# Full-array steps of TensorE placed beside the key panels of a streamed decoder block

## The chip, the cores and the metric

One Trainium2 chip, all eight NeuronCores, one program. The input of 256 tokens is cut into four chunks of 64; two cores share a chunk, and each of the two gives one half of the 2048 output columns. The cores exchange nothing: each computes the mixers of its chunk in full. The time is the device time of the slowest core in microseconds; of several runs the median is given. Below, PE is TensorE, ACT is ScalarE, DVE is VectorE, POOL is GpSimd, and SP is the queue that issues the transfers.

## The reference, cut to what matters

```python
h = rmsnorm(x, norm1_g)                       # 16 meta tokens + 256 tokens, width 2048
zq, zk, zv, zr, zlr, zcq, zckv, zkr, za, zb = split(h @ w_in)
y_a = gla_branch(zq, zk, zv, zr, zlr, ...) @ w_branch_a     # gated linear attention, 4 heads
y_b = mla_branch(zcq, zckv, zkr, ...) @ w_branch_b          # latent attention, 16 heads, rotary part, QK norm
x = x + (sigmoid(za) * y_a + sigmoid(zb) * y_b) @ w_out
g, u = split(rmsnorm(x, norm2_g) @ w_gate_up)
x = x + (silu(g) * u) @ w_down                # float32 throughout
```

## The kernel before

**The stream.** Every weight is read once from HBM, in an order written out by hand (`ORDER`, made by `stream_order`). A panel is 1 MiB (128 partitions of 2048 floats); the eight `UK` panels are half of that. SP issues one transfer per panel into a ring of `RAW = 7` buffers (`raw`), and it may issue panel p only when PE is done with panel p - 7 (semaphore `used`). So PE sets when transfers start, and the transfers set when PE may go on.

**Two kinds of panels.** An *own* panel (`own_panel`, its matmuls on L1106) multiplies the 64 tokens of the core. A stationary operand of 64 columns fills half of the array, so two matmuls run side by side, one on each column half, four such matmuls in a panel; the trace names this form 128\*64, and the order lists them as `64x512`. This text calls it the **half form**. A *key* panel (`keys_panel`: `LK`, `C`, `K`, `UK`) multiplies up to 272 positions; its stationary operand is the weight, 128 columns wide, in the **full form** (128\*128). For precision it is split in two parts: ACT copies the panel to `whi` (the high part, L543), DVE subtracts to get `wlo` (the low part, L848), and PE runs L1085, L1086 on the first and L1090 on the second. There is one `whi`; ACT writes it in the place that `split_to` has in ACT's own hand-written order.

**The program of PE.** The `K` panels come in eight groups of one key panel and three own panels; position P_KB + 4i is `K` i. Then come 6 `UQ`, 8 `ZB` and 8 `ZA` own panels, then eight groups of one `UK` panel and two `V` own panels, then `ZA` 8 to 15, and the rest of the own panels (`WA`, `UV`, `WB`, `WO`, `GU`, `DN`).

**The small steps.** Between the panels PE does short steps, nearly all in the full form:

- `turn` (L1119): after a block of own panels is copied out of PSUM to `zs`, eight matmuls against `fold` add its halves and turn it round.
- `latent_sums` (L1200), `query_latent_sums` (L1206), `gla_weights` (L1222), `latents_turned` (L1231): sums for norms, weights of the linear attention, transposes.
- `inputs_mixed` (L1273 to L1276): 14 matmuls each, eight times, beside `UQ`, `ZB` and `ZA`.
- `query_norms` (L1296 full, L1299 in 64\*64 tiles), `key_norms` (L1332, L1333), `gla_norms` (L1342).
- `scores` (L1351 in the full form, then L1353, two matmuls in a 64-column form), once for each of eight pairs of heads. DVE scales the result and finds the row bound (L1008, L1011), and ACT takes the exponential (`softmax`, L738).

Where each step stands is given by constants (`LAT_SUMS`, `WEIGHTS`, `TURN_R`, `SCORED`, ...) or by a condition on the panel number. ACT and DVE use the same constants to decide which panel they split first. In the order before, a step follows the own panel of its position, often with further own panels behind it.

Of the kernel before, what the change touches and what calls it, by code (L numbers as in the profile page):

```python
# [40 lines left out]
T = 64  # L41
HALVES = 2
S = META + SEQ
# [12 lines left out]
PAIRS = HEADS // 2  # L56
# [42 lines left out]
AT = {panel: p for p, panel in enumerate(ORDER)}  # L99
# [6 lines left out]
P_Q, P_KB, P_UQ = (AT[name, 0] for name in ("Q", "K", "UQ"))  # L106
# [16 lines left out]

LOGITS = [AT["Q", 3], AT["Q", 4], AT["Q", 6], AT["R", 0]]

LAT_SUMS, CQ_SUMS = P_KB + 5, P_KB + 17

WEIGHTS = [P_KB + 10, P_KB + 19, P_KB + 26, AT["UQ", 1]]
LATENTS = [P_KB + 14, P_KB + 22, P_KB + 30]

TURN_R, TURN_CQ, TURN_R1 = P_KB + 9, P_KB + 13, P_KB + 25


MIXED = [P_WA + 2 + 3 * m // 2 for m in range(8)]

SCORED = [P_KV + 5 + 3 * i for i in range(4)] + [P_ZA1 + i for i in range(4)]

TURNED = [P_ZA1 + 2 + i for i in range(8)]

# [7 lines left out]
TURN, KEYS, MISC = 4, 5, 7  # L147
# [8 lines left out]
def build(nc, x_keys, x_own, lk, uk, last_panel, panels, w2, gains, consts, out):  # L156
    ctx = ExitStack()
    with ctx:
        named = {}

        def s(name):
            if name not in named:
                named[name] = ctx.enter_context(nc.semaphore(name))
            return named[name]
# [35 lines left out]
        krope = put("krope", [P, S])  # L200
# [325 lines left out]
        def _(act):  # L526
# [23 lines left out]
            def evac(n, scale=None, late=2, banks=2):  # L550
                split_to(END[n] + late)
                act.wait_ge(used, END[n] + 1)
                if n:
                    act.wait_ge(s("turned"), n)
                o = zs[:, 0:512 * banks].rearrange("p (b c) -> p b c", b=banks)
                A(o, psum[:, 2 * (n % 2):2 * (n % 2) + banks, :], ACT.Copy,  # L556
                  **({} if scale is None else {"scale": scale[:, :]})).then_inc(s("evac"), 1)
# [6 lines left out]
            def gate(n, dst, late=4):  # L564
                A(dst, block_of(n, late), ACT.Copy).then_inc(s("taken"), 1)
# [70 lines left out]
            def gla_weights(h):  # L636
                split_to(WEIGHTS[h] + 2)
                act.wait_ge(s("a_in"), h + 1)
                c = slice(h * T, (h + 1) * T)
                A(at[:, :, c], tiles(psum[:, MISC, 0:2 * T]), ACT.Copy)  # L640
                for rows in (LAST_0, LAST_1):
                    last = A(at_last[rows, c], psum[LAST_0, MISC, 2 * T:3 * T], ACT.Copy)
                last.then_inc(s("a_out"), 1)

            def latents_turned(j):
                split_to(LATENTS[j] + 2)
                act.wait_ge(s("ckv_turned"), j + 1)
                if j < 2:
                    A(ckvt[:, j, :], psum[:, MISC, :], ACT.Copy).then_inc(s("ckvt_out"), 1)
                else:  # L650
                    A(ckvt_last[LAST_0, :], psum[LAST_0, MISC, :], ACT.Copy)
                    A(ckvt_last[LAST_2, :], psum[LAST_0, MISC, :], ACT.Copy).then_inc(s("ckvt_out"), 1)
# [5 lines left out]
                A(x_last_hi[32:64, :], xs[32:64, 2, i * 1024:(i + 1) * 1024], ACT.Copy).then_inc(s("x_last_hi"), 1)  # L658

            gate(B_R, sr[:, 0:8, :], TURN_R + 2 - END[B_R])  # L660
            evac(B_CQ, r1d, banks=1)
            gla_weights(0)

            c = block_of(B_CQ, TURN_CQ + 2 - END[B_CQ])[:, 0:LT, :]
            A(cq[:, :, :], c, ACT.Copy)
            A(cqsq[:, :, :], c, ACT.Square).then_inc(s("taken"), 1)
            latents_turned(0)
            last_keys(0)
            split_to(CQ_SUMS + 2)
            act.wait_ge(s("cq_sums"), 1)  # L670
            rstd(rcq[:, :], psum[:, MISC, 0:T], LORA).then_inc(s("rcq_done"), 1)
            gla_weights(1)
            evac(B_R1, r1d)
            latents_turned(1)
            split_to(P_KB + 25)
            last_keys(1)
            gate(B_R1, sr[:, 8:16, :], TURN_R1 + 2 - END[B_R1])
# [394 lines left out]
        def _(pe):  # L1072
# [38 lines left out]
            def turn(n, cols=8):  # L1111

                pe.wait_ge(s("evac"), n + 1)
                if n > B_GU:
                    pe.wait_ge(s("a_done"), n - B_GU)
                elif n:
                    pe.wait_ge(s("taken"), n)
                for t in range(cols):
                    last = M(psum[:, TURN, t * T:(t + 1) * T], zs[:, t * P:(t + 1) * P], fold[:, :], start=True, stop=True)  # L1119
                last.then_inc(s("turned"), 1)  # L1120
# [113 lines left out]
            for i in range(8):  # L1234
                if i == 0:
                    pe.wait_ge(s("lat_out"), 2)
                elif i % 2 == 0:
                    pe.wait_ge(s("k_out"), i // 2)
                keys_panel(AT["K", i], 8 * (i % 2), 8, 256, i % 2 == 0, i % 2 == 1)
                for p in range(AT["K", i] + 1, AT["K", i] + 4):  # L1240
                    name, j = ORDER[p]
                    own_panel(name, j, of_h, 4 if name == "CQ" else 2)
                    if p == LAT_SUMS:
                        latent_sums()
                    if p == CQ_SUMS:
                        query_latent_sums()
                    if p in WEIGHTS:
                        gla_weights(WEIGHTS.index(p))
                    if p in LATENTS:
                        latents_turned(LATENTS.index(p))  # L1250
                    if p == TURN_R:
                        turn(B_R)
                    if p == TURN_CQ:
                        turn(B_CQ, LT)
                    if p == TURN_R1:
                        turn(B_R1)
# [23 lines left out]
            for j in range(6):  # L1280
                own_panel("UQ", j, lambda k, c: cq[:, k, :])
                if j == 1:
                    turn(B_ZB)
                    gla_weights(3)
                if j == 3:
                    turn(B_UQ)
                if j == 5:
                    turn(B_UQ + 1)
                if j == 4:
                    inputs_mixed(0)  # L1290

            def query_norms():
                pe.wait_ge(s("am_done"), GLA_HEADS)
# [8 lines left out]
            for j in range(8):  # L1302
                own_panel("ZB", 8 + j, of_h)
                if j == 1:
                    turn(B_UQ + 2)
                if j % 2 == 0:
                    inputs_mixed(1 + j // 2)
                if j == 4:
                    pe.wait_ge(s("taken"), B_UQ + 3)
                    pe.wait_ge(s("rot2_in"), 16)  # L1310
                    M(psum[:, TURN, :], rot2[:, :], qrg[:, :, :].rearrange("p k t -> p (k t)"), start=True,
                      stop=True).then_inc(s("q_rot"), 1)
                if j == 5:
                    query_norms()

            for j in range(8):
                own_panel("ZA", j, of_h)
                if j % 2 == 0 and j < 6:
                    inputs_mixed(5 + j // 2)
                if j == 1:  # L1320
                    pe.wait_ge(s("qrope_done"), 1)
                    turn(B_ZB1)

            def key_norms(j):
                pe.wait_ge(s("ksq_done"), j + 1)
# [17 lines left out]
                                 stop=v == VT - 1)  # L1343
                last.then_inc(s("o_sums"), 1)

            def scores(i):
                pe.wait_ge(s("kn_out"), PAIRS if SCORE_BANKS[i] >= KEYS else i + 1)
                if i >= 6:
                    pe.wait_ge(s("s_out"), i - 1)
                o = psum[:, SCORE_BANKS[i], 0:S]  # L1350
                M(o, qrope[:, i, :], krope[:, :], start=True, stop=False)  # L1351
                for h in range(2):
                    last = M(o[h * T:(h + 1) * T, :], qt[:, 2 * i + h, :], kn[:, 2 * i + h, :], start=False, stop=True)  # L1353
                last.then_inc(s("scores"), 1)

            for i in range(PAIRS):
                if i:
                    pe.wait_ge(s("kn_out"), i)
                keys_panel(AT["UK", i], 0, LT, 2 * NOPE, True, True)
                for b in range(2):  # L1360
                    j = 2 * i + b
                    if j == 8:
                        pe.wait_ge(s("s_out"), 2)
                    own_panel("V", j, lambda k, c: u[:, k, 2 * (j // 8) + c, :])
                    if b == 0 and i:
                        key_norms(i - 1)
                    if j == 0:
                        turn(B_ZA)
                    if j == 8:
                        pe.wait_ge(s("s_out"), 3)  # L1370
                        turn(B_V)
                    if j == 11:
                        gla_norms(0)
                    if AT["V", j] in SCORED:
                        scores(SCORED.index(AT["V", j]))

            def probabilities_turned(i):
                pe.wait_ge(s("p_done"), i + 1)
# [9 lines left out]
            for j in range(8):  # L1388
                own_panel("ZA", 8 + j, of_h)
                if j == 1:  # L1390
                    key_norms(PAIRS - 1)
                    pe.wait_ge(s("ro_done"), 1)
                    turn(B_V + 1)
                if j < 4:
                    scores(4 + j)
                if j == 4:
                    gla_norms(1)
                if j >= 2:
                    probabilities_turned(j - 2)
# [216 lines left out]
```

## Time and profile before

| | |
|---|---|
| median of 3 runs (lowest, highest) | 874.14 us (873.8, 897.8) |
| the profiled execution | 872.77 us |
| its span on the slowest core (core 6) | 871.0 us; the other cores 863.1 to 869.1 us |
| bytes read by one core | 277.09 MB |

The profiled execution is 1.4 us below the median, and its span is 1.8 us shorter than its own time, which is what lies around the span. All rows below are of core 6.

### The profile page before, as it was taken

How to read it: one execution, taken by the hardware profiler on the slowest of the kernel's cores; microseconds unless marked ns; L12 is line 12 of the kernel's file. 1: busy time of each engine (PE TensorE's matmuls, PEld its weight loads, DVE VectorE, ACT ScalarE, POOL GpSimd, SP SyncE). 2: the span in 40 equal slices, each digit the busy share in tenths (PEclk: the TensorE clock that was granted, in tenths of full speed). 3: DMA queues.
4: the chain of work that ended last, by engine and by line, in shares of the span. 5: the costliest groups of instructions: out<-in, count | busy, mean ns of one | idle time of the engine just before them, and what ended most of it. 6: DMA issues, size and time to landing. Idle time of an engine off the chain costs nothing.

```text
span 871.0 us, 9043 instructions; the slowest of 8 cores (863.1 to 871.0 us)
## 1 busy us (share of the span) xinstructions
PE 726.1 (83%) x3948; PEld 359.5 (41%) x3948; DVE 111.4 (13%) x166; ACT 168.2 (19%) x274; POOL 111.9 (13%) x117
## 2 busy tenths in 40 slices
PE   3999999999999999999976668767666676776676
PEld 1677657665555565344622124222212222221231
DVE  0545431310101331200000000000000000000000
ACT  1545131343223443431100000100000000000000
POOL 2036200025001456400000000000000000000000
PEclk9999999999999999999999999999999999999999
DMA  8998899999979989999999999999999999999994
GB/s 226 318 333 296 268 328 327 307 307 320 348 275 283 318 281 325 329 342 336 336 333 339 339 338 329 337 341 337 340 331 340 337 339 330 339 337 339 326 342 168
DMA packets 40919, 277.94 MB, mean 319 GB/s; under 512 B 4960, under 2 KB 5728, under 8 KB 8208
## 3 DMA queue, kind: packets, MB, share of 16 engines
q1 hardware_dynamic: 40880, 277.37, 95.5%
q8 instruction: 31, 0.51, 0.2%
q14 instruction: 8, 0.07, 0.0%
HBM read 277.09 MB, written 0.26 MB: 318 GB/s over the span
## 4 chain that ended last, share of the span: by engine, by line
PE 55%; DMA 44%; SPq 0%; issue 0%; DVEq 0%; DVE 0%
DMA raw<-in_panels 43%; PE psum L1106 27%; PE psum L1119 5%; PE psum L1085 4%; PE psum L1090 4%; PE psum L1086 4%; DMA xs<-in_keys 2%; PE psum L1134 1%; PE psum L1443 1%; PE psum L1273 1%; PE psum L1222 1%; PE psum L1412 1%; PE psum L1351 1%; PE psum L1353 1%; PE psum L1153 1%; PE psum L1274 0%
## 5 line engine op out<-in xcount | busy, mean ns | idle before, releaser
L1106 PE MATMUL psum<-raw,xg 128*64 128x512 f32 x704 | 173.4, 614 | 82.2 <-DMA raw<-in_panels 80.9
L1106 PEld LDWEIGHTS psum<-raw,xg 128*64 128x64 f32 x704 | 45.3, 138 | 200.6 <-DMA raw<-in_panels 121.4
L1106 PE MATMUL psum<-raw,h_own 128*64 128x512 f32 x480 | 118.1, 622 | 10.4 <-DMA raw<-in_panels 10.4
L1119 PEld LDWEIGHTS psum<-fold,zs 128*128 128x128 f32 x504 | 58.8, 191 | 21.1 <-issue 21.0
L1119 PE MATMUL psum<-fold,zs 128*128 128x64 f32 x504 | 62.6, 277 | 0.0
L1106 PE MATMUL psum<-raw,a 128*64 128x512 f32 x168 | 41.9, 619 | 19.5 <-DMA raw<-in_panels 19.5
L1106 PEld LDWEIGHTS psum<-raw,h_own 128*64 128x64 f32 x480 | 31.2, 139 | 61.1 <-issue 57.7
L848 DVE TENSOR_TENSOR wlo<-raw,whi 128x2048 fp32r<-128x2048 f32 (+2 forms) x21 | 41.7, 1984 | 115.0 <-ACT whi L543 114.9
L1085 PE MATMUL psum<-h_hi,whi 128*128 128x272 f32 (+1 forms) x208 | 53.8, 294 | 0.0
L1086 PE MATMUL psum<-h_lo,whi 128*128 128x272 f32 (+1 forms) x208 | 52.5, 287 | 0.0
L556 ACT ACTIVATE zs<-psum,r2d 128x1024 f32<-128x1024 f32 x11 | 12.3, 1114 | 174.4 <-PE psum L1106 174.4
L1106 PE MATMUL psum<-raw,sa 128*64 128x512 f32 x128 | 32.4, 632 | 13.3 <-DMA raw<-in_panels 13.3
L1085 PEld LDWEIGHTS psum<-h_hi,whi 128*128 128x128 f32 (+1 forms) x208 | 38.4, 185 | 8.9 <-issue 7.2
L1062 DVE TENSOR_TENSOR a<-psum,sg 128x256 f32<-128x256 f32 x11 | 4.7, 425 | 276.7 <-ACT sg L826 276.7
L1106 PE MATMUL psum<-raw,om 128*64 128x512 f32 x128 | 30.3, 602 | 11.2 <-DMA raw<-in_panels 10.5
L1086 PEld LDWEIGHTS psum<-h_lo,whi 128*128 128x128 f32 (+1 forms) x208 | 38.5, 185 | 0.0
L543 ACT ACTIVATE whi<-raw 128x2048 fp32r<-128x2048 f32 (+2 forms) x21 | 32.5, 1549 | 10.8 <-PE psum L1090 10.8
L556 ACT ACTIVATE zs<-psum 128x1024 f32<-128x1024 f32 x13 | 13.3, 1025 | 98.9 <-PE psum L1106 94.4
L1106 PEld LDWEIGHTS psum<-raw,a 128*64 128x64 f32 x168 | 11.5, 137 | 47.3 <-DMA raw<-in_panels 31.0
L1106 PE MATMUL psum<-raw,u 128*64 128x512 f32 x128 | 31.0, 605 | 0.0
L1106 PE MATMUL psum<-raw,og 128*64 128x512 f32 x128 | 29.9, 601 | 0.0
L1090 PE MATMUL psum<-h_hi,wlo 128*128 128x272 f32 (+1 forms) x208 | 28.2, 287 | 0.0
(226 smaller groups left out, 669.6 us busy)
## 6 DMA issues: line engine op xcount, KB each, us to landing
raw<-in_panels SPq DMA_DIRECT2D x255, 1024.0 KB, 18.1
raw<-in_uk SPq DMA_DIRECT2D x8, 512.0 KB, 6.9
xs<-in_keys SPq DMA_DIRECT2D x4, 512.0 KB, 15.8
raw<-in_end SPq DMA_DIRECT2D x4, 256.0 KB, 10.9
raw<-in_lk SPq DMA_DIRECT2D x1, 640.0 KB, 21.2
x<-in_own SPq DMA_DIRECT2D x1, 512.0 KB, 5.6
xs<-in_keys SPq DMA_DIRECT2D x2, 128.0 KB, 18.9
out<-ys SPq DMA_DIRECT2D x2, 128.0 KB, 2.3
```

The costliest lines, as they stand in the source:

```text
L543: A(high_of(p), raw[p % RAW][:, 0:width(p)], ACT.Copy).then_inc(hi_done, 1)
L556: A(o, psum[:, 2 * (n % 2):2 * (n % 2) + banks, :], ACT.Copy, **({} if scale is None else {"scale": scale[:, :]})).then_inc(s("evac"), 1)
L848: V.tensor_tensor(wlo[p % RAW][:, 0:n], raw[p % RAW][:, 0:n], high_of(p).bitcast(F32), ALU.subtract).then_inc(lo_done, 1)
L1085: M(o, w, rhs_hi[:, k0 + k, :], start=start and k == 0, stop=False)
L1086: M(o, w, rhs_lo[:, k0 + k, :], start=False, stop=False)
L1090: last = M(psum[0:step, KEYS + c, 0:S], lo[:, k, c * step:(c + 1) * step], rhs_hi[:, k0 + k, :], start=False, stop=stop and k == nk - 1)
L1106: last = M(psum[d * T:(d + 1) * T, 2 * (n % 2) + c, :], stationary(nk * (j - first) + k + d, c), w[:, k + d, c * 512:(c + 1) * 512], start ...
L1119: last = M(psum[:, TURN, t * T:(t + 1) * T], zs[:, t * P:(t + 1) * P], fold[:, :], start=True, stop=True)
L1134: last = TR(psum[:, TURNED_X[f % 4], k0:k0 + n], xs[0:n, j, f * P:(f + 1) * P], ident[0:n, 0:n])
L1153: last = M(psum[:, b, 0:S], w2s[ROPE:LK, t * P:(t + 1) * P], lr[ROPE:LK, :], start=True, stop=True)
L1222: last = M(psum[0:n, MISC, j * T:(j + 1) * T], ke[:, 2 * h + d, k0:k0 + n], qd[:, 2 * h + d, :], start=d == 0, stop=d == 1)
L1273: M(o, x, at_hi[:, :, t, :], start=t == 0, stop=False)
```

## The change

Nothing is added to or taken from the arithmetic. The full-form steps are put directly before or directly behind a key panel, or two of them are put together, so that own panels stand in longer unbroken runs. The diff, cut to its core:

```diff
-LAT_SUMS, CQ_SUMS = P_KB + 5, P_KB + 17
-WEIGHTS = [P_KB + 10, P_KB + 19, P_KB + 26, AT["UQ", 1]]
-LATENTS = [P_KB + 14, P_KB + 22, P_KB + 30]
-TURN_R, TURN_CQ, TURN_R1 = P_KB + 9, P_KB + 13, P_KB + 25
+LAT_SUMS, CQ_SUMS = P_KB + 7, P_KB + 15
+WEIGHTS = [P_KB + 8, P_KB + 16, P_KB + 24, AT["UQ", 1]]
+LATENTS = [P_KB + 11, P_KB + 19, P_KB + 27]
+TURN_R, TURN_CQ, TURN_R1 = P_KB + 7, P_KB + 12, P_KB + 23
...
-SCORED = [P_KV + 5 + 3 * i for i in range(4)] + [P_ZA1 + i for i in range(4)]
+SCORED = [P_KV + 6 + 3 * i for i in range(4)] + [P_ZA1 + i for i in (1, 1, 3, 3)]
...
             gate(B_R, sr[:, 0:8, :], TURN_R + 2 - END[B_R])
+            gla_weights(0)
             evac(B_CQ, r1d, banks=1)
-            gla_weights(0)
+            latents_turned(0)
...
-                for p in range(AT["K", i] + 1, AT["K", i] + 4):
+                for p in range(AT["K", i], AT["K", i] + 4):
                     name, j = ORDER[p]
-                    own_panel(name, j, of_h, 4 if name == "CQ" else 2)
+                    if name != "K":
+                        own_panel(name, j, of_h, 4 if name == "CQ" else 2)
...
                 own_panel("ZB", 8 + j, of_h)
                 if j == 1:
+                    inputs_mixed(1)
                     turn(B_UQ + 2)
-                if j % 2 == 0:
-                    inputs_mixed(1 + j // 2)
                 if j == 4:
+                    inputs_mixed(2)
+                    inputs_mixed(3)
...
-                if j == 5:
+                if j == 6:
                     query_norms()
+                    inputs_mixed(4)
...
                 keys_panel(AT["UK", i], 0, LT, 2 * NOPE, True, True)
-                for b in range(2):
-                    j = 2 * i + b
+                if 2 <= i < 6:
+                    scores(i - 2, i - 1)
+                for j in (2 * i, 2 * i + 1):
...
-                    if b == 0 and i:
-                        key_norms(i - 1)
...
-                    if AT["V", j] in SCORED:
-                        scores(SCORED.index(AT["V", j]))
+                if i:
+                    key_norms(i - 1)
```

`scores` now takes a range of pairs and issues the full-form matmul of each before the two small ones of each; beside `ZA` 9 and `ZA` 11 it does two pairs at once. `inputs_mixed` 0 stands behind `UQ` 5, and 5 to 7 behind `ZA` 1, 1 and 3. No transfer is moved, and the order of the panels is the same.

PE's order in the third `K` group (`K` 2 with `CQ` 2, `CQ` 3 and `R` 8), before. It begins with the last matmuls that `K` 2 has, which are the full form, and each row `64x512 x4` is one own panel:

```order
L1090 MATMUL psum<-h_hi,wlo_60 128x272 x16
L1106 MATMUL psum<-raw_54,h_own 64x512 x4
L1119 MATMUL psum<-fold,zs 128x64 x8
L1106 MATMUL psum<-raw_55,h_own 64x512 x4
L1222 MATMUL psum<-qd,ke 128x64 x4
L1222 MATMUL psum<-qd,ke 16x64 x2
L1106 MATMUL psum<-raw_49,h_own 64x512 x4
L1085 MATMUL psum<-h_hi,whi 128x272
```

The same place now:

```order
L1090 MATMUL psum<-h_hi,wlo_60 128x272 x16
L1222 MATMUL psum<-qd,ke 128x64 x4
L1222 MATMUL psum<-qd,ke 16x64 x2
L1106 MATMUL psum<-raw_54,h_own 64x512 x4
L1106 MATMUL psum<-raw_55,h_own 64x512 x4
L1106 MATMUL psum<-raw_49,h_own 64x512 x4
L1231 MATMUL psum<-ident,lat 128x128 x4
L1085 MATMUL psum<-h_hi,whi 128x272
```

The turn has gone ahead of `K` 2, the gate weights have moved up against it, and a transpose of latents has come from the next group; the three own panels stand in one run.

PE's order in the third `UK` group (`UK` 2 with `V` 4 and `V` 5), before. L1332 and L1333 are the key norms, L1351 and L1353 a pair of scores:

```order
L1090 MATMUL psum<-ckv_hi,wlo_56 128x272 x8
L1106 MATMUL psum<-raw_50,u 64x512 x4
L1332 MATMUL psum<-ksq_hi,ones_r 128x272
L1333 MATMUL psum<-ksq_lo,ones_r 128x272
L1332 MATMUL psum<-ksq_hi,ones_r 128x272
L1333 MATMUL psum<-ksq_lo,ones_r 128x272
L1106 MATMUL psum<-raw_51,u 64x512 x4
L1351 MATMUL psum<-krope,qrope 128x272
L1353 MATMUL psum<-kn,qt 64x272 x2
```

The same group now:

```order
L1090 MATMUL psum<-ckv_hi,wlo_56 128x272 x8
L1355 MATMUL psum<-krope,qrope 128x272
L1358 MATMUL psum<-kn,qt 64x272 x2
L1106 MATMUL psum<-raw_50,u 64x512 x4
L1106 MATMUL psum<-raw_51,u 64x512 x4
L1336 MATMUL psum<-ksq_hi,ones_r 128x272
L1337 MATMUL psum<-ksq_lo,ones_r 128x272
L1336 MATMUL psum<-ksq_hi,ones_r 128x272
L1337 MATMUL psum<-ksq_lo,ones_r 128x272
L1085 MATMUL psum<-ckv_hi,whi 128x272
```

The scores stand behind the key panel with their full-form matmul first, and the key norms stand before the next key panel.

## Rows read from the trace of the kernel before

**Rows 1.** The page: DMA share in slices of 21.8 us; the queue of panels.

```profile
DMA  8998899999979989999999999999999999999994
...
q1 hardware_dynamic: 40880, 277.37, 95.5%
```

**Rows 2.** Stretches of the span: us, busy times, granted clock, DMA share, GB/s.

```profile
65.00:200.00 135.00, 135.00 (x851) 90.29 (x851) 45.86 (x55) 45.63 (x62) 25.77 (x23) 1.00 0.92 305
200.00:240.00 40.00, 40.00 (x262) 24.13 (x256) 3.11 (x6) 10.92 (x21) 13.77 (x18) 1.00 1.00 338
240.00:345.00 105.00, 105.00 (x604) 60.21 (x604) 20.51 (x30) 35.65 (x66) 38.73 (x31) 0.98 0.89 296
345.00:424.00 79.00, 79.00 (x488) 41.44 (x486) 8.30 (x22) 23.89 (x50) 16.01 (x23) 1.00 1.00 334
424.00:860.00 436.00, 310.98 (x1468) 109.72 (x1464) 10.21 (x19) 25.63 (x33) 3.09 (x2) 0.98 0.99 336
```

**Rows 3.** The chain in time, its first wait for a panel: start, us, what.

```profile
424.26 16.76 DMA raw<-in_panels
```

**Rows 4.** Transfers issued in 150:200, then in 420:460: count, KB, us to landing.

```profile
raw<-in_panels SPq DMA_DIRECT2D x17, 1024.0 KB, 8.6
...
raw<-in_panels SPq DMA_DIRECT2D x15, 1024.0 KB, 18.8
```

**Rows 5.** The chain in the seventh and eighth K groups: start, us, what.

```profile
178.23 1.93 PE psum L1119 x16
...
183.39 1.87 PE psum L1106 x8
185.25 0.32 PE psum L1085
185.58 0.13 PE psum L1086
...
191.46 3.58 PE psum L1106 x16
```

**Rows 6.** Weight loads there: start, us, line, form, idle before and what ended it.

```profile
181.00 0.14 PEld L1106 LDWEIGHTS psum<-raw,h_own 128*64 128x64 f32 x2 [0.28 <-issue]
181.95 1.26 PEld L1222 LDWEIGHTS psum<-qd,ke 128*128 128x128 f32 x12 [0.81 <-issue]
```

**Rows 7.** The chain in ZA 8 to 10, where full-form steps touch each other.

```profile
345.98 1.73 PE psum L1119 x16
347.71 0.51 PE psum L1351 x2
348.23 0.61 PE psum L1353 x4
348.84 1.72 PE psum L1106 x8
350.55 0.66 PE psum L1351 x2
```

**Rows 8.** DVE, then ACT, in two rounds of the UK loop.

```profile
296.45 0.50 DVE L1008 SCALAR_TENSOR_TENSOR sc_a<-psum,rq,rk 128x272 f32<-128x272 f32 x1 [1.70 <-PE psum L1353]
296.98 1.31 DVE L1011 CUSTOM_DVE_ANT_0 sc_a<-sc_a,mask 128x272 f32<-128x272 f32 x1
...
300.75 0.52 ACT L738 ACTIVATE sc_a<-sc_a,nb 128x272 f32<-128x272 f32 x1
...
301.25 1.05 ACT L543 ACTIVATE whi<-raw 128x1024 fp32r<-128x1024 f32 x1
```

**Rows 9.** ACT's split of a K panel.

```profile
182.63 1.89 ACT L543 ACTIVATE whi<-raw 128x2048 fp32r<-128x2048 f32 x1
```

**Rows 10.** The chain after the query norms: start, us, what.

```profile
240.68 3.02 PE psum L1106 x8
243.70 0.51 PE psum L1273
```

**Rows 11.** The stretch 240 to 243 us, columns as in the stretches above.

```profile
240.00:243.00 3.00, 3.00 (x18) 1.15 (x18) 0.00 (x0) 0.39 (x2) 0.00 (x0) 0.71 0.92 388
```

More of the change, by code:

```diff
@@ L666, in _ @@
             A(cqsq[:, :, :], c, ACT.Square).then_inc(s("taken"), 1)
-            latents_turned(0)
             last_keys(0)
@@ L672, in _ @@
             gla_weights(1)
+            latents_turned(1)
             evac(B_R1, r1d)
-            latents_turned(1)
             split_to(P_KB + 25)
@@ L1287, in _ @@
                 if j == 5:
+                    inputs_mixed(0)
                     turn(B_UQ + 1)
-                if j == 4:
-                    inputs_mixed(0)
             def query_norms():
@@ L1312, in _ @@
                       stop=True).then_inc(s("q_rot"), 1)
-                if j == 5:
+                if j == 6:
                     query_norms()
+                    inputs_mixed(4)
             for j in range(8):
                 own_panel("ZA", j, of_h)
-                if j % 2 == 0 and j < 6:
-                    inputs_mixed(5 + j // 2)
                 if j == 1:
+                    inputs_mixed(5)
                     pe.wait_ge(s("qrope_done"), 1)
                     turn(B_ZB1)
+                    inputs_mixed(6)
+                if j == 3:
+                    inputs_mixed(7)
             def key_norms(j):
@@ L1344, in gla_norms, with scores @@
                 last.then_inc(s("o_sums"), 1)
[L1346 to L1354, printed above, removed]
+            def scores(first, end):
+                for i in range(first, end):
+                    pe.wait_ge(s("kn_out"), PAIRS if SCORE_BANKS[i] >= KEYS else i + 1)
+                    if i >= 6:
+                        pe.wait_ge(s("s_out"), i - 1)
+                    M(psum[:, SCORE_BANKS[i], 0:S], qrope[:, i, :], krope[:, :], start=True, stop=False)
+                for i in range(first, end):
+                    for h in range(2):
+                        last = M(psum[h * T:(h + 1) * T, SCORE_BANKS[i], 0:S], qt[:, 2 * i + h, :], kn[:, 2 * i + h, :],
+                                 start=False, stop=True)
+                    last.then_inc(s("scores"), 1)
             for i in range(PAIRS):
@@ L1364, in _ @@
                     own_panel("V", j, lambda k, c: u[:, k, 2 * (j // 8) + c, :])
-                    if b == 0 and i:
-                        key_norms(i - 1)
[L1367 to L1373, printed above, removed]
-                    if AT["V", j] in SCORED:
-                        scores(SCORED.index(AT["V", j]))
+                if i:
+                    key_norms(i - 1)
+                if i == 0:
+                    turn(B_ZA)
+                if i == 4:
+                    pe.wait_ge(s("s_out"), 3)
+                    turn(B_V)
+                if i == 5:
+                    gla_norms(0)
             def probabilities_turned(i):
@@ L1393, in _ @@
                     turn(B_V + 1)
-                if j < 4:
-                    scores(4 + j)
+                if j in (1, 3):
+                    scores(3 + j, 5 + j)
                 if j == 4:
```

## Prediction

> **What bounds the kernel now.** Read the transfers first. The queue of panels took 95.5% of the span, and the row of DMA shares in the page has nines nearly throughout [rows 1]. That could close the matter: a kernel that waits for memory gains nothing from an order of matmuls. But the share is a mean, so cut the span into stretches. From 424 us on the cores draw 336 GB/s at a share of 0.99; from 345 to 424 us it is 334 at 1.00. That is the full rate here. Between 65 and 200 us it is 305 GB/s at 0.92, and between 240 and 345 us 296 at 0.89; only the 40 us between them reach 338 [rows 2]. So in 240 of the first 345 us something else holds the transfers back.
>
> What it is, the chain of waits tells. Once the inputs have come it is PE's work without a gap; the first piece that is a wait for a panel begins at 424.26 us [rows 3]. SP may send a panel only when PE is done with the one seven places ahead. The time from issue to landing says how near the ring is to empty: a median of 8.6 us in the K stretch, 18.8 us where memory binds [rows 4]. At 305 GB/s a panel of 1.049 MB takes 3.4 us, and six panels lie between the release of a buffer and its next use: 20 us, of which landing takes 8.6. That leaves 12 us in hand. **PE binds up to about 345 us; memory binds after.** A microsecond that PE saves before that point lets every later transfer start a microsecond sooner; one that it saves after it is worth nothing.
>
> **What the change touches: a price per change of form.** The arithmetic is the same. What differs is how often PE passes between the half form and the full form, so look for a price of passing. In the chain, two own panels in a row take 3.58 us, one alone behind a full-form step 1.87; the second of two is thus worth 1.71, and the first pays 0.16 [rows 5]. One that follows the second kind of score matmul, itself of 64 columns, takes 1.72, without the payment [rows 7]. On the other side, the first matmul of a key panel behind an own panel takes 0.32 us, the next 0.13: 0.19 to 0.20 paid [rows 5]. The turn takes 1.93 us behind an own panel [rows 5] and 1.73 behind key norms [rows 7], again 0.20. The first score matmul takes 0.66 behind a panel and 0.51 behind a turn, 0.15 [rows 7]. The weight loads show what is paid: inside an own panel the loader rests 0.28 us between pairs, and ahead of the first full-form load 0.81 us with nothing named that it waits for [rows 6]. It does not run ahead of the last half-form matmuls.
>
> So one step taken out from between own panels and put against a full-form neighbour saves a way in and a way out, 0.16 + 0.20 = 0.36 us, or 0.31 if it is a score.
>
> The Trainium skill, TensorE: Matmul & The Clock Gate, section Step-by-step: what each phase is for, says that the emptying of one matmul overlaps the filling of the next, so that a run of matmuls costs its columns alone. By that rule the order is free and the sum below would be zero, which is the second rival. The Trainium skill, TensorEngine Tiling (Array Packing), section Key Properties, says "Mode switching requires drain". The trace agrees with the second at these seams (0.32 us against 0.13) and with the first inside a run.
>
> **How many.** Counting the changes of form in PE's order gives 214 before and 158 after, so 28 round trips fewer. By place: 10 in the K groups, 5 among `UQ`, `ZB` and `ZA` 0 to 7, 12 in the UK groups, 1 beside `ZA` 8 to 11. (In the first UK group the turn goes; each of the next ones loses the trip round the key norms, and four also the one round the scores.) The query norms keep their 16 changes; they only stand one panel later. The last trip lies behind 345 us, where the rate is already full, and counts nothing. Of the other 27, 4 are scores.
>
> **The sum.** 27 ways out at 0.16 us = 4.3; 23 ways in at 0.20 = 4.6; 4 at 0.15 = 0.6. Together 9.5 us of PE time, all of it where the chain is PE.
>
> Can the transfers follow? Between 65 and 345 us they bring 135 x 305 + 40 x 338 + 105 x 296, which is 85.8 MB, a mean of 306 GB/s [rows 2]. In 270.5 us instead of 280 that is 317, under the 336 that they can do. They lie closest to their limit in the 40 us in the middle, but what PE gains there only uses up part of the 12 us in hand, and the slower UK groups give it back. At the end of the UK loop the passage to the memory-bound part is gradual, so I take off 0.6 us for the last two or three trips. **Gain 8.9 us.** Profiled time 872.8 - 8.9 = 863.9 us; the median of the runs shown stands 1.4 higher, so **865.2 us**, 1.0% less. That is far under the 2% that a measurement of this kernel can tell from no change.
>
> **The edits that cost nothing, and what covers them.** A full-form step moved toward a key panel must find its operands ready, or PE stands, and behind it the key panel and its release of a buffer.
>
> - K groups. `turn(B_R)` comes two own panels behind the end of its block, 3.4 us. ACT has to be done with a split by then, 1.89 us [rows 9], which it can begin as soon as the key panel before is done, one own panel earlier, and with the copy of the block. `latents_turned(0)` comes three own panels, 5.1 us, behind the weights whose small copies and masking it waits for. A split of the next key panel still fits in those 5.1 us. I take zero; if one cover failed, it would be about 1 us in one group.
> - `inputs_mixed` 2 and 3 stand back to back. They use two different banks, and the copies they wait for belong to calls two places back. Zero.
> - The UK loop is the tight one. In rounds 2 to 5 ACT copies the next high part behind the softmax, in its queue, and the softmax now waits for scores that PE computes just behind the key panel instead of a round earlier. Add it up from the end of the key panel: scores 0.51 + 0.61 [rows 7], DVE 0.50 + 1.31 and the read of the bound, some 1.9, softmax 0.52 and its read, then the copy 1.05 [rows 8]: 4.7 us. PE meanwhile has scores 1.12, two own panels 3.43, key norms (four matmuls at 0.13 and the way in) 0.7: 5.2 us. Half a microsecond in hand, in four rounds. I take zero.
> - The clock. Behind the query norms, eight times a full-form matmul with one column and two small ones, the granted clock falls: a mean of 0.71 in the 3 us from 240 [rows 11], a mix of the 2.4 and the 1.2 GHz level. The own panel takes 3.02 us in place of 1.87 and the next matmul 0.51 in place of 0.32 [rows 10]; with its successors about 1.6 us. The query norms stay, so the loss should too; it could be anything from nothing to 3 us, which goes into the range.
>
> **The rivals.**
>
> *The transfers absorb part of it* (0.16). For: the share is 0.89 to 0.92 even where PE binds [rows 2], so idle time is only 0.08 x 135 + 0.11 x 105 = 22 us, and no row shows a rate between 306 and 334 GB/s held for long. The three own panels now release three buffers in a burst with a long gap behind. Against: the 12 us in hand. If half is lost: 872.8 - 4.7 + 1.4 = 869.5 us. The Trainium skill, Perfetto Trace Analysis, section Identifying the Most-Contended Engine, says to improve the busiest engine, here the transfers by the share; by it alone this change would do nothing, and the stretches speak against that.
>
> *The order costs nothing by itself* (0.08). The seams might be a feature of how ends are modelled, or be paid in another place. Against: turn and scores show both prices for the same instruction [rows 5, 7]. Then the time is that of before, 874.1 us.
>
> *Slower* (0.06): the UK rounds turn into waits. Place: the key panel of rounds 3 to 6 waits for its high part behind the softmax. It decides from the point where the chain of 4.7 us grows past 5.2 us, and it eats the whole gain at 5.2 + 9.5 / 4 = 7.6 us. At 8.2 us it would cost four times 3.0 = 12 us, a time of 874.1 - 8.9 + 12 = 877.2 us. For: this queue had a round of slack and now has half a microsecond; DVE steps stretch when GpSimd runs. Against: 1.31 us is already a stretched one.
>
> *The forecast, the trips saved and PE binding* (0.66); the remaining 0.04 is for a larger gain, for example if the clock no longer falls.
>
> **How the numbers follow.** The forecast case alone gives 863.5 to 867. Its bounds: a full 9.5 us and the clock loss gone is 11.1 us, 863.0; I go to 862 for the prices that are rounded. Upward the range takes in the partly absorbed case and goes to 871. That leaves out the no-gain and the slower case and a little below, under 2 in 10. Faster by over 2% needs 17.5 us, almost twice what the 27 trips are worth: 0.02. Slower by over 2% needs waits of 26 us: 0.03. Within 2%: 0.95.
>
> **What the profile after would show.** Own panels in runs of three in the K groups at 1.87 + 1.71 + 1.71; turns at 1.73 where they stand beside another full-form step; the K stretch about 3.6 us shorter, `UQ` to `ZA` about 1.8, the UK stretch about 4; the first wait for a panel in the chain some 9 us before 424, or earlier in the program; 317 GB/s in place of 306 between 65 us and the end of the UK loop; no wait of PE for ACT's high part. I am wrong if such waits stand in the UK loop, if the share is 1.00 there at less than 330 GB/s, or if matmuls at the new seams between two full-form steps of different operands take more than 0.13 us.

## The result and the profile after

| | before | after |
|---|---|---|
| median of 6 runs each (lowest, highest) | 885.31 us (873.63, 897.8) | 866.84 us (863.54, 887.66) |
| mean of the undisturbed runs | 873.9 us (3 runs) | 865.7 us (4 runs) |
| the profiled execution | 872.77 us | 865.9 us |
| its span on the slowest core | 871.0 us (core 6) | 864.1 us (core 1) |
| mean of its eight cores | 866.3 us | 860.9 us |

The ratio of after to before is **0.9905, with a 95% interval of 0.988 to 0.993**: 8.3 us less, between 6 and 10.5. Three of the six runs of before (896 us and more) and two of the six of after (887 us and more) fell in a slower state of the chip; they are why the two medians lie 18.5 us apart, and the ratio and the means of undisturbed runs leave them out. The forecast was 865.2 us, 1.0% less.

The same rows of after. First the page, which answers [rows 1]: the DMA share in slices of 21.6 us, and the queue of panels.

```profile
DMA  8999899999979999999999999999999999999994
...
q1 hardware_dynamic: 40880, 277.37, 96.7%
```

Then the stretches, with the columns of [rows 2], on core 1 of after:

```profile
65.00:200.00 135.00, 135.00 (x880) 93.64 (x878) 44.74 (x56) 46.64 (x64) 24.95 (x23) 1.00 0.95 313
200.00:240.00 40.00, 40.00 (x254) 25.49 (x250) 2.98 (x6) 9.97 (x19) 13.74 (x18) 0.95 1.00 337
240.00:345.00 105.00, 104.90 (x625) 62.70 (x625) 19.52 (x35) 39.37 (x74) 38.15 (x35) 0.99 0.96 314
345.00:424.00 79.00, 78.31 (x491) 41.88 (x489) 7.05 (x15) 22.31 (x43) 10.77 (x18) 1.00 1.00 332
424.00:860.00 436.00, 307.79 (x1436) 106.93 (x1432) 10.22 (x20) 24.21 (x32) 3.09 (x2) 0.98 0.98 330
```

Read four things in them. Where PE binds, the transfers go faster: 313 GB/s for 305, and 314 for 296. Over the 280 us from 65 on that is 135 x 313 + 40 x 337 + 105 x 314 = 88.7 MB, 317 GB/s in place of 306. PE is still busy throughout, now with 880 and 625 matmuls where it had 851 and 604. The 330 GB/s in the last row, where 336 stood, are no slower transfers: the stretch ends at 860 us, and in after little is left to send by then (156 GB/s from 845 to 860 us, where before had 312). And between 200 and 240 us the granted clock is 0.95 where it was 1.00; that is taken up below. The last stretch again, cut at 845 us, with the panels still in full flow; first core 6 of before, then core 1 of after:

```profile
424.00:845.00 421.00, 300.86 (x1428) 107.30 (x1424) 10.21 (x19) 25.63 (x33) 3.09 (x2) 0.98 1.00 336
```

```profile
424.00:845.00 421.00, 294.76 (x1388) 103.22 (x1384) 10.21 (x19) 23.49 (x30) 3.09 (x2) 0.99 1.00 336
```

Over the eight cores it is 336 to 338 GB/s before and 336 to 337 after, at a share of 1.00.

The chain of waits in the third K group on core 1 of after (start, us, what), the place of the first pair of order listings:

```profile
121.68 1.17 PE psum L1222 x12
122.84 5.30 PE psum L1106 x24
128.14 0.59 PE psum L1231 x4
128.73 0.13 PE psum L1085
```

Three own panels take 5.30 us, 1.87 + 1.71 + 1.71. The gate weights take 1.17 us behind a key panel; the same group of before, on core 6, had them between own panels at 1.36:

```profile
127.22 1.36 PE psum L1222 x12
```

And the key panel begins at 0.13 us, where [rows 5] had 0.32. The turn has gone ahead of the key panel, behind the latent sums:

```profile
113.23 0.66 PE psum L1200 x2
113.88 1.73 PE psum L1119 x16
115.61 0.18 PE psum L1085
```

It takes 1.73 us, as where it touched the key norms in [rows 7]. The key panel's first matmul takes 0.18 us there, 0.05 more than behind the transposes: a small price between two full-form steps, which the forecast had set at nothing and had named as a sign of being wrong.

A round of the UK loop, core 1, before and then after:

```profile
289.82 1.87 PE psum L1106 x8
291.69 0.32 PE psum L1332
...
292.39 1.87 PE psum L1106 x8
294.25 0.66 PE psum L1351 x2
```

```profile
283.55 0.46 PE psum L1355 x2
284.01 0.61 PE psum L1358 x4
284.62 3.43 PE psum L1106 x16
288.05 0.32 PE psum L1336
...
288.74 0.13 PE psum L1085
```

L1355 and L1358 are the scores, L1336 and L1337 the key norms. The full-form score matmuls fall from 0.66 to 0.46 us behind the key panel, two own panels cost 3.43 in place of 3.74, and the next key panel starts without a payment. No piece is a wait. The waits of PE over the whole span of after, all of them (what was waited for, us in total, times, longest), have no high part of ACT (`whi`) among them:

```profile
PE psum L1106 <- DMA raw<-in_panels: 137.5, 112, 10.7
PE psum L1134 <- DMA xs<-in_keys: 3.2, 1, 3.2
PE psum L1106 <- ACT zs L556: 1.1, 1, 1.1
PE psum L1106 <- ACT om L565: 0.7, 1, 0.7
```

**Three stages, eight cores.** The ends of L1090 in `K` 0, `K` 7, `UK` 0 and `UK` 7 are landmarks that every kernel and core has. The differences of their times in the chain, in us:

| | before | after | difference |
|---|---|---|---|
| `K` 0 to `K` 7, every core within 0.03 | 93.72 | 90.90 | -2.82 |
| `K` 7 to `UK` 0, by core | 81.5 five times, 82.9 three times | 80.3 to 80.4 six times, 78.8 to 78.9 twice | -2.05 in the mean |
| `UK` 0 to `UK` 7, every core | 63.20 | 59.48 | -3.72 |

The first and the last line are the counted trips. Nine of them lie wholly in the first stretch, 3.24 us, and one transpose of latents comes into it, 0.39 us, which leaves 2.85; measured 2.82. In the last it is 11 trips, 4 of them scores, 3.76 us by the same prices; measured 3.72. The middle one should have shown six trips and the transpose that went out of it into the first, 2.6 us. From one short core to another it does (81.5 to 78.8), but six of the eight cores are now at its long level, where three were.

**Where the difference goes then.** The last `UV` panels (L1443 before, L1448 after) are the last long piece in which PE still sets the pace. The turn behind them begins, on core 1 of before and of after, at:

```profile
423.34 1.94 PE psum L1119 x16
```

```profile
414.72 1.94 PE psum L1119 x16
...
423.11 15.39 DMA raw<-in_panels
```

The `UV` panels end 8.6 us earlier. From there to the end of the span the cores take 444.1 us in the mean before and 447.2 after. So 8.5 us come off the PE-bound part in the mean of the cores, and about 3 go back behind that point, which leaves the mean span 5.4 us shorter; the slowest core is 6.9 us shorter, since before it stood further out from the others. Over the undisturbed runs it is 8.2.

### The profile page after: what moved, and what is told of

Its sections match the earlier page's. It is cut to its first block, busy times and chain, and to the rows that moved or that the text cites. A ratio compares the mean times of both kernels' runs of the same rounds, so it can differ in the third digit from the quotient of the medians.

```text
span 864.1 us, 9043 instructions; the slowest of 8 cores (858.3 to 864.1 us)
## 1 busy us (share of the span) xinstructions
PE 717.1 (83%) x3948; PEld 362.6 (42%) x3948; DVE 109.3 (13%) x166; ACT 169.4 (20%) x274; POOL 106.0 (12%) x117
## 4 chain that ended last, share of the span: by engine, by line
PE 54%; DMA 44%; SPq 0%; POOL 0%; issue 0%; DVEq 0%; ACT 0%; DVE 0%; POOLq 0%
DMA raw<-in_panels 43%; PE psum L1106 26%; PE psum L1119 5%; PE psum L1085 4%; PE psum L1090 4%; PE psum L1086 4%; DMA xs<-in_keys 1%; PE psum L1134 1%; PE psum L1448 1%; PE psum L1274 1%; PE psum L1417 1%; PE psum L1222 1%; PE psum L1358 1%; PE psum L1153 1%; PE psum L1275 0%; PE psum L1276 0%
## 5 line engine op out<-in xcount | busy, mean ns | idle before, releaser
L1106 PE MATMUL psum<-raw,h_own 128*64 128x512 f32 x480 | 114.4, 619 | 10.7 <-DMA raw<-in_panels 10.7
L1106 PE MATMUL psum<-raw,u 128*64 128x512 f32 x128 | 29.0, 595 | 0.0
L1090 PE MATMUL psum<-h_hi,wlo 128*128 128x272 f32 (+1 forms) x208 | 28.1, 287 | 0.0
```

The source lines that it names most:

```text
L1090: last = M(psum[0:step, KEYS + c, 0:S], lo[:, k, c * step:(c + 1) * step], rhs_hi[:, k0 + k, :], start=False, stop=stop and k == nk - 1)
L1106: last = M(psum[d * T:(d + 1) * T, 2 * (n % 2) + c, :], stationary(nk * (j - first) + k + d, c), w[:, k + d, c * 512:(c + 1) * 512], start ...
```

## The experiments

All four ran on one other chip, in turn with the kernel before: 866.14 us in the median of 25 runs, 865.1 in the mean of the 15 undisturbed ones. The first three are the kernel before with one part of the change each.

**The K groups alone.**

```diff
-LAT_SUMS, CQ_SUMS = P_KB + 5, P_KB + 17
-
-WEIGHTS = [P_KB + 10, P_KB + 19, P_KB + 26, AT["UQ", 1]]
-LATENTS = [P_KB + 14, P_KB + 22, P_KB + 30]
-
-TURN_R, TURN_CQ, TURN_R1 = P_KB + 9, P_KB + 13, P_KB + 25
+LAT_SUMS, CQ_SUMS = P_KB + 7, P_KB + 15
+
+WEIGHTS = [P_KB + 8, P_KB + 16, P_KB + 24, AT["UQ", 1]]
+LATENTS = [P_KB + 11, P_KB + 19, P_KB + 27]
+
+TURN_R, TURN_CQ, TURN_R1 = P_KB + 7, P_KB + 12, P_KB + 23
...
+            latents_turned(0)
...
-                for p in range(AT["K", i] + 1, AT["K", i] + 4):
+                for p in range(AT["K", i], AT["K", i] + 4):
                     name, j = ORDER[p]
-                    own_panel(name, j, of_h, 4 if name == "CQ" else 2)
+                    if name != "K":
+                        own_panel(name, j, of_h, 4 if name == "CQ" else 2)
```

> The kernel before with the K-group part of the change alone. It takes 10 of the 28 round trips out of PE's order, one of them in the eighth group, where the full-form transpose of the last latents also moves ahead of the key panel. Theory (price per round trip 0.36 us, PE binds until about 345 us): 10 x 0.36 = 3.6 us less, the stretch from the end of K 0 to the end of K 7 shorter by 9 x 0.36 - 0.39 = 2.85 us. Rival (the order of full-form steps costs nothing, the gain of the whole change comes from somewhere else): no change. Rival (the transfers take part of it back): under 2 us less in the time although the stretch is 2.85 us shorter.

Measured: ratio 0.9966, interval 0.9948 to 0.9984; the mean of 11 undisturbed runs is 862.5 us, 2.6 less than before. The stretch `K` 0 to `K` 7 is 90.90 or 90.91 us on every core, as in the whole change, and `UK` 0 to `UK` 7 stays at 63.20. The own panels of the third group and the transposes behind them, on core 1, read like those of after:

```profile
120.29 5.30 PE psum L1106 x24
125.59 0.59 PE psum L1231 x4
```

What follows: this part acts where it stands and nowhere else, and its price is that of the rows. With the 0.66 us less between `K` 7 and `UK` 0 in the mean of the cores, the stages give 3.5 us of the 3.6; about 1 us of it does not reach the end, though the interval (1.4 to 4.5 us) reaches over that.

**The UK loop alone**, with the pairs of scores beside `ZA`.

```diff
-SCORED = [P_KV + 5 + 3 * i for i in range(4)] + [P_ZA1 + i for i in range(4)]
+SCORED = [P_KV + 6 + 3 * i for i in range(4)] + [P_ZA1 + i for i in (1, 1, 3, 3)]
...
-            def scores(i):
-                pe.wait_ge(s("kn_out"), PAIRS if SCORE_BANKS[i] >= KEYS else i + 1)
+            def scores(first, end):
+                for i in range(first, end):
+                    pe.wait_ge(s("kn_out"), PAIRS if SCORE_BANKS[i] >= KEYS else i + 1)
...
                 keys_panel(AT["UK", i], 0, LT, 2 * NOPE, True, True)
+                if 2 <= i < 6:
+                    scores(i - 2, i - 1)
...
-                    if b == 0 and i:
-                        key_norms(i - 1)
...
+                if i:
+                    key_norms(i - 1)
...
```

> The kernel before with the part on the UK groups and ZA 8 to 11 alone: 13 round trips fewer, 12 of them before memory binds. Theory: 7 x 0.36 + 4 x 0.31 = 3.76 us less between the ends of UK 0 and UK 7, and about 4 us less in the time. Rival (memory already binds in the last UK groups and takes back what PE gains): the stretch is 3.7 us shorter, the time 2 us or less. Rival (the high part waits behind the softmax): PE has waits for ACT's high part in rounds 3 to 6.

Measured: ratio 0.996, interval 0.9946 to 0.9975; mean of 5 undisturbed runs 862.3 us, 2.8 less. `UK` 0 to `UK` 7 is 59.48 us on every core, `K` 0 to `K` 7 is 93.7 as before. A round of it on core 1:

```profile
287.18 0.46 PE psum L1351 x2
287.64 0.61 PE psum L1354 x4
288.25 3.43 PE psum L1106 x16
```

In the UK loop PE waits for `whi` on no core here either; the one such wait of the run is 0.3 us on core 7, before 60 us. The rival in which these rounds wait behind the softmax has fallen, in this kernel and in the whole change. Of 3.7 us that PE saves, 2.8 arrive.

**The input mixing and the query norms alone**, the steps beside `UQ`, `ZB` and `ZA`.

```diff
...
                 if j == 1:
+                    inputs_mixed(1)
                     turn(B_UQ + 2)
-                if j % 2 == 0:
-                    inputs_mixed(1 + j // 2)
                 if j == 4:
+                    inputs_mixed(2)
+                    inputs_mixed(3)
...
-                if j == 5:
+                if j == 6:
                     query_norms()
+                    inputs_mixed(4)
...
```

> The kernel before with the part on UQ, ZB and ZA 0 to 7 alone: 5 round trips fewer, and the query norms one panel later, directly ahead of an inputs_mixed. Theory as predicted: 1.8 us less. Theory after seeing the trace of the changed kernel (the clock falls for longer behind the query norms and takes 1.45 us back): 0.3 to 0.4 us less, and the surplus over the usual prices in the own panel and the inputs_mixed behind the norms is about 3.0 us in place of 1.6.

Measured: ratio 0.9986, interval 0.997 to 1.0002, so it can't be told from nothing. The mean of 6 undisturbed runs is 864.0 us, 1.1 less. `K` 7 to `UK` 0 takes 80.9 to 81.0 us on five cores and 79.5 on three: two levels, 1.4 us apart, and 1.6 us under before in the mean of the cores. The time can't decide between the two expectations; the stage lies near the 1.8 us of the first, and a surplus of about 3 us stands on the five long cores alone. Core 1 is at the lower one, and its chain shows what that one still pays, in `inputs_mixed` 4 behind the norms:

```profile
239.90 0.45 PE psum L1273
240.35 0.21 PE psum L1274
...
243.12 5.42 PE psum L1106 x24
```

Its matmuls take 0.21 us in place of 0.12, and the whole step 3.22 us (239.90 to 243.12), where it takes 1.87 behind an own panel at the full clock. What follows: the mixing, and no longer an own panel, now pays for the clock, some 1.5 us with the own panel behind it on this core, and 1.4 more on the five others.

**The change with the norms put back** one panel earlier, so that `ZB` 14 follows them, and `inputs_mixed` 4 after `ZB` 14; all else as in the change. An own panel again separates the two, and one round trip is given back for it.

```diff
+                if j == 5:
+                    query_norms()
                 if j == 6:
-                    query_norms()
                     inputs_mixed(4)
```

> The changed kernel with the query norms put back behind ZB 5, where they stood before, and inputs_mixed 4 left behind ZB 6: one round trip more, 0.36 us. If the longer fall of the clock comes from the norms standing directly ahead of an inputs_mixed, the time is 1.45 - 0.36 = 1.1 us under that of the changed kernel, or about 9.4 us under that of the kernel before. If the length of the fall is a matter of when the chip looks and not of what stands behind, it is 0.36 us over the changed kernel, or 7.9 us under the kernel before, and the cores differ from each other in what the fall costs.

Measured: ratio 0.9901, interval 0.9878 to 0.9924; mean of 4 undisturbed runs 856.8 us, 8.3 less than before on that chip. `K` 7 to `UK` 0 is 79.07 to 79.16 us on **all eight** cores, 0.85 under the mean of the whole change and 1.25 under its six long ones. Core 2, from the end of the norms:

```profile
235.39 2.79 PE psum L1106 x8
238.18 0.51 PE psum L1274
...
239.75 0.12 PE psum L1277
...
240.71 5.30 PE psum L1106 x24
```

The clock falls here too: the own panel costs 0.92 over its 1.87, and the mixing takes 2.53 us (to 240.71) for 1.87, together 1.6 us. On the two short cores of the changed kernel the stage is 78.8 us, 0.3 less than here, which is the trip. On its six long ones it is 1.25 more. What follows: where the clock's loss is the short one, the place behind the norms is worth its trip; what the changed kernel loses is that more of its cores are at the long level. All eight cores short is what the first expectation says, and the second had the cores differ; but the interval of the time, 6.6 to 10.6 us, holds both 9.4 and 7.9. Whether the 0.85 us in the mean of the cores reaches the end was not settled. Both kernels come out at the same ratio (0.9901 and 0.9905, on two chips, each known to a quarter of a per cent), and they did not run side by side. So this kernel is not shown to beat the change.

**Parts and whole.** The three parts give -0.34, -0.40 and -0.14%, together -0.88%, against -0.95% for the whole. They add up within their intervals: no part needs another.

## Why the prediction held, and where it did not

The mechanism and the price of a change of form held. Two terms of the sum were mis-sized: the loss to the clock, taken over unchanged at about 1.6 us, and the 0.6 us taken off for the passage to the memory-bound part.

**What binds.** Right. PE is busy without a gap up to the UK loop's end, the rate there rises from 306 to the 317 GB/s forecast, and each part of the change shortens its own stage. The rival in which the transfers absorb half has a gain of 4.7 us; the interval of the ratio ends at 6. Two of the signs of being wrong did show, both small. One is the 0.18 us at a seam between two full-form steps. The other is the share at the end of the UK loop, here on core 6 of before and then on core 1 of after:

```profile
300.00:327.00 27.00, 27.00 (x166) 16.79 (x163) 8.60 (x14) 12.52 (x26) 14.58 (x11) 1.00 0.84 276
```

```profile
300.00:327.00 27.00, 27.00 (x176) 18.22 (x174) 8.36 (x14) 11.77 (x23) 12.07 (x12) 1.00 0.99 325
```

On the eight cores the share goes from 0.80 to 0.92 up to 0.97 to 1.01, at 320 to 330 GB/s. The transfers are at their limit there before the loop ends, and a further saving of PE in this place would probably run into them; as it is, PE waits for no panel there.

**The price of a form change.** Right, by stages on eight cores: -2.82 and -3.72 us, with only the seams changed. The Trainium skill, TensorEngine Tiling (Array Packing), section Key Properties, says that changing the tiling mode drains TensorE. The trace agrees: the same key panel matmul takes 0.32 us behind an own panel and 0.13 behind a transpose. The rule that a run of matmuls costs its columns alone, from the Trainium skill, TensorE: Matmul & The Clock Gate, section Step-by-step: what each phase is for, fits the own panels inside a run (the second costs 1.71 us) and does not hold across forms, so the rival that the order costs nothing has fallen. A run that only inserts seams and changes nothing else was not tried; the price is read from rows and from stages, and the part of it that is the change of form and not of operands is argued.

**By place.** The K part was put at about 3.6 us shorter. The landmark stretch holds 2.82 of it, since the trip of the eighth group lies outside and a transpose comes in. The UK part, about 4, measured 3.72. The part from `UQ` to `ZA`, about 1.8, is where a step failed: in the mean of the cores it gave 1.4, which is the 2.05 of the middle stage less the 0.66 that the K part alone gives there.

**The term that was mis-sized: the clock.** The prediction said that "the query norms stay, so the loss should too", at about 1.6 us. It did not stay. Core 1 before and core 1 after, in the clock's trough:

```profile
239.85 2.83 PE psum L1106 x8
242.68 0.51 PE psum L1273
...
244.21 0.12 PE psum L1276
```

```profile
236.12 0.52 PE psum L1296 x2
236.94 0.51 PE psum L1274
...
240.01 0.21 PE psum L1277
240.22 6.49 PE psum L1106 x24
```

Before: the own panel costs 0.96 over its 1.87 and the mixing 0.6 over its 1.87, 1.6 us. After: the mixing 3.28 - 1.87 = 1.4, the three own panels 6.49 - 5.30 = 1.2, and the last norms 0.4: 3.0 us. At the end of the norms their pairs go from 0.31 to 0.52 us, at the lower of the two levels, 1.2 GHz. The bound given, "anything from nothing to 3 us", held the value; the chosen one was half of it. The same loss stood on three cores before, where `ZB` 14 took 3.61 us. Counting cores in six kernels, it stands on 8 of 32 with an own panel behind the norms, and on 11 of 16 with the mixing behind them. That looks like an effect of the place, but the places come in few executions, and the experiment with the norms back (none of eight) can't say how much is chance. **Open.**

**The 0.6 us taken off for the passage.** Too small by the profiled runs, where the part behind the `UV` panels is 3.0 us longer in the mean of the cores. The packets in the traces divide it. At the end of the `UV` panels 131.35 MB had landed before and 130.99 after, so 0.35 MB more were still to come: 1.0 us. The rest came at 335.8 GB/s for 336.7: 1.2 us. And from where all but the last 0.7 MB had landed, the end took 11.5 us for 10.7: 0.8 us. The first is what the 0.6 us stood for, time in hand that was spent earlier. The other two come from one execution of each kernel, and no run ties them to the change. The runs of the parts give up less: of 3.5 and 3.7 us that the stages saved, 2.6 and 2.8 arrive in the time (their intervals are some 1.5 us to each side). With the norms back the stages save 9.4 us; in the mean of the cores over the undisturbed runs 9.1 of it arrive (860.1 us before in 15 runs, 850.9 in 4), and in the time of the slowest core 8.3. So the size of this term stays open, between a few tenths and 3 us.

**Why the number came out so near all the same.** Of the PE time worked out, 0.5 us went to the clock and some 3 us behind the `UV` panels, both in the mean of the cores, and by that mean the profiled spans are 5.4 us shorter, not 8.9. The time, though, is that of the slowest core. The slowest of before stood 4.7 us over its mean, that of after 3.2, and over the undisturbed runs the difference is 8.2. The profiled execution, forecast at 863.9 us, took 865.9; the 1.4 us that the forecast added for the median was not there in after, whose undisturbed runs have a mean 0.2 under the profiled one. So 865.2 forecast and 865.7 measured agree partly by luck, through terms that offset each other; confirmed as worked out are the stages on each side of the clock's trough.

**The landmark in the chain.** "The first wait for a panel some 9 us before 424" was a poor one. On core 1 it moved from 436.88 to 423.11, on core 6 from 424.26 to 427.07: it stands at whichever panel is the first to be late. The end of the `UV` panels, 8.6 us earlier on core 1, is the one that carries.

**The waits.** Forecast at nothing, and right for the K groups and rounds 3 to 6. One link is new that was not forecast, at the end of the UK loop, core 1:

```profile
327.18 3.58 PE psum L1106 x16
330.76 0.32 PE psum L1336
...
331.64 1.34 POOL ksq L484
...
333.03 0.65 POOL ksq_hi L487
...
333.75 1.35 POOL ksq_lo L489
...
335.14 0.40 PE psum L1336
```

In the chain, GpSimd writes the squares of the eighth pair once PE has read those of the seventh (L1336 and L1337, from 330.76), and it takes 3.5 us for that. PE meanwhile does `ZA` 8 and `ZA` 9, which the chain leaves out, 3.58 us as in [rows 5]; so it waits less than 0.1 us. The slack of this place is used up, and a further step taken out of it would turn into a wait.

## What to carry to other kernels

Where the trace shows a price for the first instruction of a new tile form, count the changes of form in the engine's order and group the steps; price a trip by the same instruction in its two neighbourhoods, and check it on a stage between two landmarks, core by core, where 0.02 us can be read, and not only on the total. Look at the granted clock around what is moved, on every core: a loss that "stays" can come out at another size. And a saving in an early stage is worth its full size only if the stage that memory binds starts from the same state; compare there the bytes that have landed, and close a stretch before the last transfer does, or its mean rate reads low.

## What was not expected of the hardware

- The clock's trough costs one of two amounts, 1.6 or 3.0 us, about 1.45 us apart, in the same instructions of the same kernel on different cores: 81.5 and 82.9 us in the middle stage of before, 78.8 and 80.3 of after.
- Between two full-form steps there is a small price as well, 0.05 us from a turn (64 columns moving) to a key panel (272): 0.18 against 0.13.
- With all eight cores streaming, every core held 336 to 338 GB/s from 424 to 845 us before and 336 to 337 after, at a DMA share of 1.00. With the norms back, on the other chip, it was 341 to 342 (424 to 835 us).
